# The even layer's DeltaNet and attention parts with another order of units, fill and products

**Trace summary.** The page is one execution under the profiler, slowest core; times in us unless marked ns, Lnnn a source line. Parts: engine busy times, 40 slices in busy tenths (PEclk is TensorE's granted clock), DMA queues, the critical chain, the costliest instruction groups (busy, mean ns, idle before and its releaser), DMA issues.

```text
span 1458.9 us, 19831 instructions
## 1 busy us (share of the span) xinstructions
PE 1391.2 (95%) x6775; PEld 1138.7 (78%) x6775; DVE 843.6 (58%) x1235; ACT 619.7 (42%) x865; POOL 181.2 (12%) x177
## 2 busy tenths in 40 slices
PE   5979999899989999999999999999999999999996
PEld 4769878677767888888888777777778888888874
DVE  5666675566655666435555556667556664355542
ACT  4333232355543444223334566666444442233342
POOL 1031033011222100000001312122220000000011
PEclk9979979899989999999999999999999999999998
DMA  6421011012323642333313422324223323334132
GB/s 190 147 58 30 20 39 30 15 44 58 115 58 102 171 131 73 107 108 92 110 54 90 129 71 82 89 70 112 76 58 98 103 72 107 109 87 114 55 90 58
DMA packets 218642, 124.80 MB, mean 86 GB/s; under 512 B 6048, under 2 KB 215435, under 8 KB 218341
## 3 DMA queue, kind: packets, MB, share of 16 engines
q1 hardware_dynamic: 213744, 112.54, 27.4%
q0 software_dynamic: 3664, 11.58, 2.8%
q10 hardware_dynamic: 1188, 0.08, 0.1%
HBM read 119.94 MB, written 9.48 MB: 89 GB/s over the span
## 4 chain that ended last, share of the span: by engine, by line
PE 86%; DVE 5%; ACT 5%; issue 3%; DMA 1%; POOL 0%; ACTq 0%; DVEq 0%; SPq 0%; POOLq 0%
PE acc L619 24%; PE acc L620 23%; PE acc L621 23%; PE R L720 4%; ACT wh L373 2%; PE R L874 2%; PE R L863 1%; PE R L846 1%; PE R L658 1%; PE R L847 1%; PE R L740 1%; DVE wl L377 1%; DVE cta L1362 1%; PE R L718 1%; DMA xin<-in_x 1%
## 5 line engine op out<-in xcount | busy, mean ns | idle before, releaser
L619 PE MATMUL acc<-mh,wh 128*128 128x512 f32 x1120 | 456.4, 408 | 9.5 <-DVE ml L1315 5.4
L621 PE MATMUL acc<-mh,wl 128*128 128x512 f32 x1120 | 442.0, 395 | 0.0
L620 PE MATMUL acc<-ml,wh 128*128 128x512 f32 x1120 | 441.4, 394 | 0.0
L377 DVE TENSOR_TENSOR wl<-raw,wh 128x2048 fp32r<-128x2048 f32 x116 | 251.8, 2171 | 135.8 <-ACT wh L373 135.7
L373 ACT ACTIVATE wh<-raw 128x2048 fp32r<-128x2048 f32 x116 | 210.1, 1811 | 145.7 <-PE acc L621 144.3
L619 PEld LDWEIGHTS acc<-mh,wh 128*128 128x128 f32 x1120 | 213.9, 191 | 56.0 <-issue 9.2
L621 PEld LDWEIGHTS acc<-mh,wl 128*128 128x128 f32 x1120 | 213.1, 190 | 46.2
L620 PEld LDWEIGHTS acc<-ml,wh 128*128 128x128 f32 x1120 | 214.0, 191 | 41.5 <-issue 2.6
L494 POOL TENSOR_TENSOR ssum<-ssum,sq 128x512 f32<-128x512 f32 x32 | 52.0, 1624 | 716.8 <-ACT sq L1007 716.1
L619 PE MATMUL acc<-ah,wh 128*128 128x512 f32 x352 | 137.7, 391 | 0.4 <-DVE wl L377 0.3
L621 PE MATMUL acc<-ah,wl 128*128 128x512 f32 x352 | 137.0, 389 | 0.0
(11 more groups left out here) (285 smaller groups left out, 1780.5 us busy)
## 6 DMA issues: line engine op xcount, KB each, us to landing
raw<-in_ffn_w_in SPq DMA_DIRECT2D x88, 512.0 KB, 5.0
raw<-in_even_w_in SPq DMA_DIRECT2D x24, 512.0 KB, 5.2
raw<-in_ffn_w_out SPq DMA_DIRECT2D x32, 384.0 KB, 4.1
raw<-in_ffn_w_out SPq DMA_DIRECT2D x32, 320.0 KB, 3.6
raw<-in_odd_w_qkv SPq DMA_DIRECT2D x16, 512.0 KB, 4.5
rel_bias_extended<-rel_bias_rows POOLq DMA_DIRECT2D x16, 320.0 KB, 4.0
raw<-in_even_w_out SPq DMA_DIRECT2D x8, 512.0 KB, 4.6
raw<-in_odd_w_qkv SPq DMA_DIRECT2D x16, 256.0 KB, 3.1
```

The lines of the kernel that those rows point to most:

```text
L377: nc.vector.tensor_tensor(wl[s][:, 0:n], raw[s][:, 0:n], wh[s][:, 0:n].bitcast(F32), ALU.subtract).then_inc(sem(f"w_tail{s}"), 1)
L619: nc.tensor.matmul(o, ah_, bh_, start=first, stop=False)
L620: nc.tensor.matmul(o, ah_, bl_, start=False, stop=False)
L621: return nc.tensor.matmul(o, al_, bh_, start=False, stop=last)
```

**Starting point.**

| | before |
|---|---|
| time, median of 3 runs | 1458.18 us (1453.2 to 1458.56) |
| the profiled execution's own time | 1460.56 us |
| its span in the profile | 1458.9 us |
| TensorE (PE) matmul busy | 1391.2 us (95%) |
| VectorE (DVE) busy | 843.6 us (58%) |
| ScalarE (ACT) busy | 619.7 us (42%) |
| GpSimd (POOL) busy | 181.2 us (12%) |
| mean granted TensorE clock | 0.964 |

**Computes.**

```python
# layer 0 (even)
h = rmsnorm(x, even_norm_mix[e])
dn_qkv, dn_a, dn_b, dn_gate, fq, fk, fv = split_cols(h @ even_w_in[e], IN0_SPLITS)
dn_qkv = jax.nn.silu(causal_dwconv(dn_qkv, even_dn_conv[e]))
o_a = gated_deltanet(...)                  # chunked delta rule, 4 heads of 128
o_a = rmsnorm(o_a, even_dn_norm[e]) * jax.nn.silu(dn_gate...)
o_b = diff_attention(qd, kd, fv..., lam)   # softmax(q1 k1) - lam * softmax(q2 k2), 4 heads, q and k with rotary
o_b = (rmsnorm(o_b, even_diff_subln[e]) * (1.0 - lam_init))
x = x + jnp.concatenate([o_a, o_b], axis=-1) @ even_w_out[e]
# layer 1 (odd)
cq, ck, cv = split_cols(h @ odd_w_qkv[o_i], (D_MODEL, D_MODEL, D_MODEL))
o_c = chunk_band_attention(...)            # 16 heads of 64, bias by relative position
x = x + o_c @ odd_w_out[o_i]
# behind each layer
gate, up = split_cols(h @ w_in, (D_FF, D_FF))
gate = causal_dwconv(gate, conv_w) + conv_b
x = x + (jax.nn.silu(gate) * up) @ w_out
```

**Change tried.**

- A group of up to four contraction tiles now runs its four head products first, then four of one mixed form, then four of the other. The head products wait for the weight heads alone (`w_head`), those with a weight tail for `w_tail`, those with an activation tail for it. Before, all waited for both, and the three forms of one contraction tile stood together.
- DeltaNet units are ordered as queries and keys of both heads of a pair, then values and gates of both. The weight splits of a unit and the convolution are cut into smaller pieces on DVE and placed at named points of the chain.
- The fill is one chain from the second DeltaNet unit through the four attention units to the output projection, given in counted groups (`give`, `upto`), and it crosses from one pair or head to the next. The output norm of a DeltaNet pair or of an attention head is finished within the next one.
- Scores: the two heads' 64-row halves are products of their own, on the two halves of the rows in turn, with three forms each; the two of a block come together. Transposed probabilities have a buffer for all blocks, and the products with the values come at the end. The odd layer's pairs are made in the same way.
- Masks of the DeltaNet's decay, the heads' copies and some splits move between POOL, ACT and DVE.

```diff
-            def begin(s, g):
-                pe.wait_ge(sem(f"w_tail{s}"), g + 1)
...
-            def features(s, g, mov, tiles=2, kn=KD, norm=None, srcwait=None):
-                begin(s, g)
...
-                        last = mm3(acc[2 * s + t][:, :], ws[0][:, t, k, :], ws[1][:, t, k, :],
-                                   mov[0][:, k, :], mov[1][:, k, :], k == 0, k == kn - 1)
+            HEADS = (True, True)
+            def features(s, g, mov, tiles=2, kn=KD, norm=None, ready=None, halves=None):
+                last_form = (True, False) if norm is not None or ready is not None else (False, True)
+                forms = (HEADS, (not last_form[0], not last_form[1]), last_form)
...
+                    for k0 in range(0, kn, 4):
+                        ks = range(k0, min(k0 + 4, kn))
+                        for form in forms:
+                            if t == 0 and k0 == 0 and form == HEADS:
+                                if halves is None:
+                                    pe.wait_ge(sem(f"w_head{s}"), g + 1)
...
+                            if t == 0 and k0 == 0 and not form[0]:
+                                if halves is None:
+                                    pe.wait_ge(sem(f"w_tail{s}"), g + 1)
...
+                            for k in ks:
...
+                                last = nc.tensor.matmul(acc[2 * s + t][:, :], ws[0 if form[0] else 1][:, t, k, :],
+                                                        mov[0 if form[1] else 1][:, k, :],
+                                                        start=form == HEADS and k == 0,
+                                                        stop=form == last_form and k == kn - 1)
...
-                        nc.tensor.matmul(r[:, w], qs[m][:, b * P:(b + 1) * P], kh[m][:, w], start=True, stop=False)
-                        done(nc.tensor.matmul(r[:, w], qs[m][:, b * P:(b + 1) * P], kl[m][:, w], start=False,
-                                              stop=True), ph, f"s{t}", i)
+                for step, (x_, y) in enumerate(((0, 0), (0, 1), (1, 0))):
+                    for m in (0, 1):
+                        ins = nc.tensor.matmul(r[m][:, w], qs[x_][half[m], b * P:(b + 1) * P], ks[y][half[m], w],
+                                               start=(step == 0), stop=(step == 2))
...
-            run(both(first, dn_units(1)))
-            dn_pair(0, both(dn_units(2), dn_units(3)))
-            dn_pair(1, attn_units(UNIT["diff"]))
-            rope_products(-1)
-            with pe.Fori(0, NH - 1) as i:
-                attention("diff", i, attn_units(i + (UNIT["diff"] + 1)))
+            run(first)
+            fill = chained(dn_units(1), dn_units(2), dn_units(3), *(attn_units(UNIT["diff"] + i) for i in range(NH)),
+                           out_terms(out0, (range(6), (6,)), heads_wait, 1))
+            dn_pair(0, fill)
+            upto(fill, 68)
+            dn_pair(1, fill)
+            upto(fill, 120 + AHEAD)
+            post_sums(1)
+            for i in range(NH):
+                diff_head(i, fill)
+                if i < NH - 1:
+                    upto(fill, 120 + 24 * (i + 1) + AHEAD)
+                else:
+                    give(fill, 4)
+                diff_sums(i)
```

More of the change, by code:

```diff
@@ L48 @@
 ALPHA = 4
+TURNED = [P * b * (b + 1) // 2 for b in range(NB)]
+AHEAD = 8
 LINE = 40
@@ L133 @@
 BANK.phase("norm0", NORM_JOBS[1:], 1)
-BANK.phase("dn", DN_JOBS, NH // 2)
-BANK.phase("diff", DIFF_JOBS, NH, lead=("rot_q", "rot_k"))
+for _p in (0, 1):
+    BANK.phase(f"dn{_p}", DN_JOBS[_p], 1)
+BANK.phase("dn2", DN_POST, 1)
+BANK.phase("rope", ROPE_JOBS, 1)
+for _i in range(NH):
+    BANK.phase(f"diff{_i}", [j for j in DIFF_JOBS if (_i or j[0] != "ro") and (_i < NH - 1 or j not in ROPE_JOBS)], 1)
+BANK.phase(f"diff{NH}", DIFF_POST, 1)
 BANK.phase("norm1", NORM_JOBS, 1)
@@ L306, in build @@
         att.close()
+        odd = ExitStack()
+        o_aq, o_ak, o_vf = [sb(f"odd_{n}", [P, S], F32, odd) for n in ("aq", "ak", "vf")]
+        o_av = sb("odd_av", [P, NB, P], F32, odd)
+        o_ns = [sb(f"odd_ns{n}", [P, S], F32, odd) for n in (0, 1)]
+        o_pr = [[sb(f"odd_pr{b}{m}", [P, S], F32, odd) for m in (0, 1)] for b in (0, 1)]
+        o_pT = sb("odd_pT", [P, 5 * S], F32, odd)
+        gb = [sb(f"gb{n}", [P, S], F32, odd) for n in (0, 1)]
+        o_nm = sb("odd_nm", [P, 8], F32, odd)
+        o_rs = sb("odd_rs", [P, 8], F32, odd)
+        o_rr = sb("odd_rr", [P, 8], F32, odd)
+        odd.close()
         mixer.close()
@@ L419, in _ @@
             w0 = T["even_w_in"][0]
[L420 to L426, removed]
+            for p in (0, 1):
+                for h in (0, 1):
+                    c = (2 * p + h) * P
+                    load(h, 2 * p, pair(h, w0, c + C_Q, c + C_K))
+                if p == 0:
+                    sp.dma_start(cst[:, P:], T["consts"][:, P:]).then_inc(sem("cst_rest"), 16)
+                for h in (0, 1):
+                    c = (2 * p + h) * P
+                    load(h, 2 * p + 1, pair(h, w0, c + C_V, c + C_GATE))
+                if p == 0:
                     for k in range(4):
@@ L511, in _ @@
             for p in range(NH // 2):
[L512 to L524, removed]
+                ph = f"dn{p}"
                 for h in (0, 1):
@@ L540, in _ @@
                             .then_inc(sem(f"A_E{h}"), 1)
[L543 to L556, removed]
+                for h in (0, 1):
+                    e = d[h]
+                    read(pool, ph, f"qk{h}", 0)
+                    pool.tensor_tensor(blk(e["qkD"]), blk(e["qkD"]), rows(triu), ALU.mult).then_inc(sem(f"qkD{h}"), 1)
             pool.wait_ge(sem("conv"), 12 * NH)
-            pool.wait_ge(sem("A_E1"), 4 * (NH // 2))
-            clear_tails(0)
+            pool.wait_ge(sem("qkD1"), NH // 2)
             with pool.Fori(0, NH) as i:
@@ L751, in dn_pair @@
                     each("grow", h, d[h]["gbc"], triu)
-                    r = job("dn", f"gcol{h}", p)
+                    r = job(ph, f"gcol{h}", 0)
                     nc.tensor.matmul(r[:, 0:NB], triu, gh[h][:, :], start=True, stop=True)
-                    done(nc.tensor.matmul(r[:, NB:2 * NB], ones, gh[h][:, :], start=True, stop=True), "dn", f"gcol{h}", p)
-                run(fill, 2)
-                spread("rk", "sqk", "dk")
-                step("kk", "kh", "kh", ["rk"])
-                spread("rq", "sqq", "dq")
@@ L771, in dn_pair @@
-                step("U3", "A8", "U", ["U2", "A8"])
+                    done(nc.tensor.matmul(r[:, NB:2 * NB], ones, gh[h][:, :], start=True, stop=True), ph, f"gcol{h}", 0)
+                give(fill, 4)
+                spread(p, "rk", "sqk", "dk", p)
+                if p:
+                    post_rows(p - 1)
+                give(fill, 4)
+                step(4, "kk", "kh", "kh", ["rk"])
+                spread(p, "rq", "sqq", "dq", p)
+                give(fill, 4)
+                step(4, "qk", "kh", "qh", ["rq"])
@@ new lines, in dn_pair @@
+                step(4, "ktok", "kh", None)
+                two, one_ = (2, 1) if p == 0 else (1, 1)
+                step(two, "At", "A", None, need=[("A_E", 4 * p + 1)])
+                step(two, "A2", "At", "A", ["At"])
+                step(two, "A2t", "A", "At")
+                step(two, "U1", "A2", "U", ["A2"], [("U0", p + 1)])
+                step(two, "A4", "A2t", "A2", ["A2t"])
+                step(two, "A4t", "A2", "A2t")
+                step(two, "U2", "A4", "U", ["U1", "A4"])
@@ new lines, in diff_sums, with diff_rows, diff_head, turned @@
+            def diff_sums(i):
+                pe.wait_ge(sem("sqo_diff"), i + 1)
+                r = job(f"diff{i}", "oc", 0)
+                done(token_sums(r, 0, osd), f"diff{i}", "oc", 0)
+            def diff_rows(i):
+                pe.wait_ge(sem("do_diff"), i + 1)
+                r = job(f"diff{i + 1}", "ro", 0)
+                done(nc.tensor.matmul(r[:, :], ones, osd[:, :], start=True, stop=True), f"diff{i + 1}", "ro", 0)
+            def diff_head(i, fill):
+                ph = f"diff{i}"
+                def turned(b):
+                    pe.wait_ge(sem("pn_diff"), 4 * i + b + 1)
+                    r = job(ph, f"t{b}", 0)
+                    done(turn(r, 0, pr[b % 2][0], b), ph, f"t{b}", 0)
+                g = (4, 4, 4, 4, 3, 3) if i < NH - 1 else (3, 3, 3, 3, 2, 2)
+                scores(ph, 0, 0, i)
+                give(fill, g[0])
+                if i:
+                    diff_rows(i - 1)
+                else:
+                    post_rows(1)
+                values(ph, 0, UNIT["diff"] + i, vf)
+                scores(ph, 0, 1, i)
+                give(fill, g[1])
+                turned(0)
+                scores(ph, 0, 2, i)
+                give(fill, g[2])
+                turned(1)
+                scores(ph, 0, 3, i)
+                give(fill, g[3])
+                turned(2)
+                if i < NH - 1:
+                    rope_products(i + 1)
+                give(fill, g[4])
+                turned(3)
```

(211 more changed lines are left out.)

1055 lines of the change are left out of this document (520 added, 535 removed), and 7 rows, old and new, of the table _DN.

**Outcome.** Change in run time: -2.3%.

The changed kernel takes 1423.09 us (median of 4 runs, 1422.72 to 1423.34) where the kernel before takes 1458.12 us: the ratio is 0.9766, with a 95% interval of 0.9743 to 0.9789. It is 35 us faster; the two profiled executions lie 37.2 us apart (spans of 1458.9 and 1421.7 us).

What follows compares the result with a forecast made beforehand. TensorE, busy for 95% of the span, was taken to bound the kernel nearly everywhere. Seams (30 us) and packed scores (9 us) gave 1458 - 30 - 9 = 1419 us; the forecast said 1418 us, between 1388 and 1450.

Steps and rivals of the forecast that it cites:

- The clock goes with the idle time: Four seams of the even layer's mixer: of 38 us lost, half is idle time, half the lower clock going with it.
- 30 of the 38 us in four seams come back: Even layer's mixer: fill put into four seams that lose 13.6, 5.4, 10.9 and 8.5 us wins back 30 us.
- The one ahead of the first pair: Seam before the first DeltaNet pair, even layer: loses 13.6 us; the pair now starts with queries and keys alone.
- VectorE would hold some of the gain: Even layer's mixer seams: VectorE, with 17 to 18.5 us of work in the worse stretches, holds some of the 30 us.
- Packed scores save 9 us: Attention scores: row halves run side by side, three steps a block instead of four; 0.31 x 2.5 x 12 = 9 us saved.
- The reordered groups change nothing in the MLPs: MLPs: same products, already without a gap at full clock, so the reordered groups change nothing.
- The slower way: Odd layer's 8 pairs: new in-order queue waits, row halves in turn, some 3 us a pair; even layer half won; about 1465 us.

**Why the prediction was right in its sum and wrong in some of its terms.**

**The main cause.** The change made the kernel 35 us faster, 1458 to 1423 us, because TensorE no longer runs dry at the seams of the even layer's mixer, above all where the DeltaNet part meets the attention (idle time and time lost to the clock fell from 12.5 to 1.4 us) and between the attention heads (13.0 to 1.5 us). Three parts of it carry the gain. With the rows of the output norms put right behind their sums again, in place of behind the next head's first scores and fill, the kernel took 1443.5 us; with all products waiting for heads and tails at once, 1431.8 us; with the eight groups of projection work at the seam into the attention put a little earlier, 1429.2 us. With these three undone together it took 1455.3 us beside 1453.8 us for the kernel before on the same chip, a ratio of 1.0008 (0.9990 to 1.0026), so all other parts of the change come to nothing in sum. TensorE's work at full clock didn't change (1338.7 and 1338.0 us): of the gain, 11 us were idle time, and 25.5 us were time lost to the lower clock (by the profiles, which lie 37 us apart).

**"The clock goes with the idle time."** This held, and made up over two thirds of the gain. In the stretch of 275 to 300 us TensorE was busy for 19.3 us at a clock of 0.73 before; the changed kernel shows 23.6 us at 1.00 in the same stretch. With the norms' rows put back, waits of at most 2.4 us between the heads were enough for clocks of 0.92 to 0.96. The Trainium skill, "TensorE: Matmul & The Clock Gate", section "What's actually happening", says that a monitor in the chip sets the array's clock to full or to half by how busy TensorE has been. The traces agree: 52.5 us went to the lower clock before and 27.0 us after, with 67.7 and 56.7 us of idle time.

**"30 of the 38 us in four seams come back."** The step failed; its total came out by luck. The four seams named (ahead of the first DeltaNet pair, between the pairs, into the attention, ahead of the output projection) lost 48.6 us before, in windows somewhat wider than the prediction's, and 32.1 us after: 16.5 us came back. The seam into the attention gave 11.1 us of it (12.5 to 1.4 us). The one ahead of the first pair was to give up most of 13.6 us, since the pair starts with queries and keys alone. It lost 16.2 us in a window of 50 us before and 15.1 us after: TensorE comes to the pair earlier and then waits 7.1 us for ScalarE's squares of the same queries and keys, which come behind 7.3 us of VectorE's convolution without a break. That VectorE would hold some of the gain was right there; but the 17 to 18.5 us of work that the prediction read in "the worse stretches" were those of the worst and of the mildest of its four, and the two between them had 12.0 and 10.9 us. The seam between the pairs went from 10.2 to 8.6 us, the output projection from 9.7 to 7.0 us. That the mixer as a whole still ends 32.8 us earlier is due above all to the seams between the attention heads (13.0 to 1.5 us), which the prediction had not counted.

**"Packed scores save 9 us."** The mechanism was right and the term mis-sized, and in the odd layer its sign was wrong. Two products on the two row halves do run at the same time: a step of two takes 0.24 us from start to start at 512 columns in the middle of a block, as much as one product of the full 128 rows took before. The Trainium skill, "TensorE: Matmul & The Clock Gate", section "Part 3: Packing small matmuls — row/col tiling", says that matmuls of few rows on different row groups run concurrently. The trace agrees by that 0.24 us. But over the four widths of a pair the scores took 2.91 us before and 2.66 us after: 0.25 us saved, where 0.78 us was forecast. The prediction took 0.31 us for every step of 512 columns, and 0.31 us was only the first of two products before; the second took 0.24 us. It also took the saving to be in proportion to the width: of the 0.53 us that were missing, 0.37 us lie at 128 and 256 columns, where packing lost 0.14 us and saved nothing. Then a new wait of 0.69 us came into each odd pair, since the values and the first probabilities go through one bank of PSUM, where TensorE's results go, one right behind the other, and TensorE must wait until ScalarE has copied the values out. The pair grew from 25.61 to 26.09 us. With the values in another bank the pair took 25.17 us and the kernel 1414.6 us, 8.5 us less than the changed kernel, so that wait had turned a small gain into a loss.

**"The reordered groups change nothing in the MLPs."** Inside them this held: 112 products in 25 us, before and after. At their starts it failed. The stretches from the output projections into the two MLPs lost 6.4 and 6.6 us to idle time and clock before, and 3.5 and 4.0 us after. Putting back the common wait for heads and tails cost the kernel 8.8 us and brought these two to 6.3 and 7.4 us, since the first products behind a norm then wait for VectorE's tails. The prediction had put this at nothing.

**The slower way** that the prediction named, new waits in the odd layer's in-order queue, did come about, at 0.7 us a pair and not at 3 us, and the row halves did not run one after the other. The prediction had taken the pairs to be free of waits before; 7 of them had one of 0.16 us each, for probabilities.

So the forecast of 1418 us missed by only 5 us because the terms that were too large (the first seams, the scores) and those that were too small or absent (the heads, the starts behind a norm) nearly made up for each other: the sum was right in good part by luck.

**What to carry to other kernels.**

Keep a few groups of independent products back for each place where TensorE must wait for another engine, and finish a norm's last product behind the next part's first work rather than at once: here each microsecond of idle time put back brought between one and somewhat over two more of lower clock (3.5 and 4.5 us with the common wait for heads and tails put back, 7.7 and 13.4 us with the norms finished at once, 2.0 and 4.4 us with the fill put earlier). Take account of a change by idle time, time lost to the lower clock ((1 - clock) x span) and work at full clock for each stretch; the sum tells at once whether work was saved or only waits. When small products are packed closer, look at which PSUM bank each goes to: two jobs in a row on one bank put an eviction between them.

**What was not expected of the hardware.**

A block of packed 64-row products had a price at its edges here. In the changed kernel the first four 512-column products behind a 512-column block took 1.03 us from 838.21 to 839.24 us and the next four 0.92 us, and a 128-column block of scores took 0.48 us packed in three steps, where it had taken 0.17 us twice as products of 128 rows. Packing lost time at 128 columns, was even at 256 (0.55 us both) and won at 384 (0.90 to 0.72 us) and 512 columns (1.12 to 0.91 us).
